# Four decode heads of an mLSTM layer in one block, and w_out loaded during the last prompt head

## The chip, the cores and the metric

The kernel runs on all 8 cores of one Trainium2 chip. Each core gets one prompt of 2048 tokens and 16 of the 128 decode samples, and there is no exchange between cores. The metric is the time of the slowest core in device microseconds. Engines are named PE (matrix products), PEld (its weight loads), DVE (vector), ACT (scalar), POOL (GpSimd) and SP (sync; here it only issues transfers and holds barriers).

## The reference, cut to what matters

One layer: norm, one combined projection, four mLSTM heads and a short convolution side by side, their concatenation times w_out, then an MLP and a gated embedding. For a decode sample the mLSTM step has length one, and what one head computes is:

```python
scores = (q . k) * dm                      # dm, dec, emt: per sample and head, computed earlier
num    = scores * v + dec * (q @ C)        # C: 128 x 128 state of this sample and head
den    = scores + dec * (q . n)
h      = num / max(abs(den), emt)
h      = h * rsqrt(mean(h*h) + EPS) * mh_norm * sigmoid(og)
C_new  = dec * C + dm * outer(k, v)
n_new  = dec * n + dm * k
...
x = x + concat(mLSTM, conv) @ w_out        # prompt tiles and samples alike
```

Per core that is 16 samples by 4 heads, with 4 x 16 states of 128 x 128 in float32: 1 MB (1.05 million bytes) per head in and out.

## The kernel before

One program is written by `build`. A small scheduler, `Sched`, keeps one list of operations per engine. Each engine runs its list strictly in the order in which the code emitted it; dependencies follow from names in `reads` and `writes` and become semaphore waits, with a transfer counted as done when it has landed. A transfer is an operation of the engine that issues it, so an issue that has to wait stops everything behind it on that engine. `S.barrier` is an SP operation that waits for everything named in an old region.

Prompt part: x stays in SBUF as 17 tiles, 16 of 128 tokens and one of the 16 samples. The normed input lies transposed in `hT`. The four heads run one after the other (loop at L678): projections out of `hT`, chunk states and k/q projections interleaved (`pass12`, `fm_proj`), then a loop over 16 chunks in which ACT makes an exponential (L772), POOL masks it (`affine_select`, L775), DVE multiplies it into the scores (L782) and PE uses it. After this come the head's normalization on DVE (to L822), transposes on PE (L829) and copies into `mixT`.

The stage of the change begins with the barrier behind head 3 and ends with the barrier ahead of the MLP (L989). In it:

- w_out is loaded in two column halves by POOL, with a cast to bf16 (L857).
- `load_state(h)` issues from SP the states of head h (L864, 1 MB), n (L866) and the decay broadcast to all partitions (L867). There are two buffers, `sChb`; heads 0 and 1 are loaded at the start, 2 and 3 behind `sample_head(0)` and `sample_head(1)`.
- `out_proj(t)` multiplies tile t of `mixT` by w_out (2 x 8 products of 512 columns, through the helper `mm_group` at L403); DVE adds the result into x (L877), then ACT squares the tile for the next norm (`norm_sq`, L322).
- `sample_head(h)` does one decode head. First the small operations on 16 partitions up to the denominator (L891 to L905). PE multiplies q into the 16 states with one-column float32 products (L910); ACT copies out and PE transposes (L915). DVE forms and normalizes the output (L917 to L931, with one POOL power at L927), PE transposes it back (L934). Then n is updated, wv = dm * v is written to DRAM (L945) and read back broadcast to all partitions (L946, 1 MB, one buffer). 16 updates of the state follow, each an ACT scale (L951) and a DVE multiply-add (L953) through two small buffers, and the store (L956).
- The loop at the end runs four tiles, then one head, four times, and then the tile of the samples.

The 8 PSUM banks are handed out in turn, one for each result of PE, so PE can run up to 8 results ahead of DVE.

## Time and profile before

| what | value |
|---|---|
| median of 2 runs | 1338.73 us (1335.51 to 1341.96) |
| the profiled execution's own time | 1344.76 us |
| its span (slowest core, core 0) | 1343.2 us |
| spans of the 8 cores | 1316.1 to 1343.2 us |
| PE, DVE, ACT, POOL busy | 972.4, 669.5, 414.5, 119.6 us |
| w_out issued / next stage's first weight load issued | 558.56 / 718.05 us |

How to read the rows of the next section. In a row of a timeline the numbers are start and duration in us, then engine, line, operation, what is written and read, and how many instructions the row merges; the bracket holds the idle time of that engine ahead of it and who ended it. A row of the chain in time has start, duration and what the chain ran through. A row of windows has the stretch and its length, then the busy time of PE, PEld, DVE, ACT and POOL with the count of instructions that touch the stretch, then the mean granted clock of PE as a share of 2.4 GHz, the busy share of the DMA engines and GB/s. In answers on one line or tile, three durations are minimum, median and maximum in ns. PE durations are those of one pipelined product, so they overlap: the pace is the distance of the starts.

### The profile page before, as it was taken

Reading aid. Unit: us, or ns where it says so; the run is one execution under the profiler, and the core shown is the slowest. Engines: PE = TensorE matmul, PEld = TensorE weight load, DVE = VectorE, ACT = ScalarE, POOL = GpSimd, SP = SyncE. Lnnn points to the kernel's source line nnn. Section 1 sums busy time; section 2 is a strip of 40 time slices with the busy share of each in tenths; the row PEclk is TensorE's granted clock in tenths of the full one; section 3 lists DMA queues with packets and bytes.
Section 4 is the critical chain, followed back from the end, with each engine's and each line's share of the span. In section 5 each row is a group of like instructions: output and inputs, shape, how many; then the busy total and the mean of one; then the engine's idle time right before and its main releaser. Section 6 shows DMA issues by size and latency. Waiting matters only on the chain.

```text
span 1343.2 us, 19219 instructions; the slowest of 8 cores (1316.1 to 1343.2 us)
## 1 busy us (share of the span) xinstructions
PE 972.4 (72%) x5305; PEld 489.4 (36%) x5384; DVE 669.5 (50%) x1351; ACT 414.5 (31%) x962; POOL 119.6 (9%) x177
## 2 busy tenths in 40 slices
PE   1315990946738386066762899999999999997796
PEld 0312440523324142033432444444444444444442
DVE  1312761253453635425444474737566574656597
ACT  4711220452524435013335403030211202046554
POOL 1110101012020201100002100000000000001132
PEclk9557995977959687577775899999999999998798
DMA  8026675207013010333326472222312121000033
GB/s 252 2 7 47 25 48 48 24 3 63 3 30 34 7 28 3 60 68 95 96 95 114 61 117 55 40 57 41 55 32 33 32 32 32 1 2 1 1 126 128
DMA packets 85436, 67.08 MB, mean 50 GB/s; under 512 B 43634, under 2 KB 73090, under 8 KB 84818
## 3 DMA queue, kind: packets, MB, share of 16 engines
q0 software_dynamic: 46096, 28.86, 18.7%
q1 hardware_dynamic: 39234, 36.98, 10.7%
q8 instruction: 46, 0.75, 0.2%
q14 instruction: 60, 0.49, 0.2%
HBM read 81.63 MB, written 13.08 MB: 71 GB/s over the span
## 4 chain that ended last, share of the span: by engine, by line
PE 64%; DMA 12%; DVE 10%; issue 6%; ACT 5%; SPq 1%; POOL 1%; DVEq 0%; ACTq 0%; POOLq 0%
PE psum L403 59%; DMA arena<-w_in 4%; PE psum L363 3%; DMA arena<-w_out 2%; ACT arena L350 2%; DMA arena<-wvscr 1%; DMA arena<-nmix 1%; DMA arena<-pp 1%; ACT arena L793 1%; DVE arena L953 1%; DVE arena L877 1%; ACT arena L951 1%; DVE arena L782 1%; DVE arena L796 1%; SPq L294 1%
## 5 line engine op out<-in xcount | busy, mean ns | idle before, releaser
L403 PE MATMUL psum<-arena 128*128 128x512 bf16 (+6 forms) x4509 | 885.1, 351 | 100.4 <-DMA arena<-w_in 50.0
L403 PEld LDWEIGHTS psum<-arena 128*128 128x128 bf16 (+1 forms) x4588 | 411.5, 100 | 555.5 <-issue 149.2
L1059 DVE TENSOR_TENSOR arena<-arena,psum 128x512 f32<-128x512 f32 (+1 forms) x272 | 185.7, 686 | 45.9 <-PE psum L403 42.1
L1046 ACT ACTIVATE arena<-psum 128x512 f32<-128x512 f32 (+1 forms) x160 | 78.8, 513 | 355.9 <-PE psum L403 354.2
L1048 DVE TENSOR_TENSOR arena<-arena,psum 128x512 bf16<-128x512 f32 (+1 forms) x160 | 90.6, 583 | 129.2 <-ACT arena L1046 129.2
L363 PE MATMUL psum<-arena 128*128 128x128 bf16 x384 | 42.7, 310 | 96.6 <-ACT arena L350 96.6
L363 PEld LDWEIGHTS psum<-arena 128*128 128x128 bf16 x384 | 39.9, 146 | 99.5 <-issue 99.5
L322 ACT ACTIVATE arena<-arena 128x1024 bf16<-128x1024 f32 (+1 forms) x51 | 53.9, 1056 | 64.4 <-DVE arena L877 49.4
L713 DVE CAST arena<-psum 128x128 bf16<-128x128 f32 x64 | 18.7, 292 | 98.6 <-ACT arena L710 98.6
L829 PE MATMUL psum<-arena 128*128 128x128 bf16 x64 | 7.5, 311 | 70.8 <-DVE arena L822 70.8
L369 DVE TENSOR_SCALAR arena<-psum,arena 128x512 bf16<-128x512 bf16 x48 | 23.0, 483 | 46.0 <-PE psum L363 35.3
L373 ACT ACTIVATE arena<-psum,arena 128x512 bf16<-128x512 bf16 x48 | 32.6, 687 | 33.0 <-PE psum L363 22.6
L748 DVE SCALAR_TENSOR_TENSOR arena<-arena 128x129 f32<-128x129 f32 x64 | 22.5, 352 | 38.9 <-ACT arena L744 36.8
L877 DVE TENSOR_TENSOR arena<-arena,psum 128x512 f32<-128x512 f32 (+1 forms) x34 | 22.5, 684 | 38.1 <-PE psum L403 35.8
L951 ACT ACTIVATE arena<-arena 128x128 f32<-128x128 f32 x64 | 22.4, 394 | 61.9 <-DVE arena L953 61.7
L775 POOL TENSOR_SCALAR_AFFINE_SELECT arena<-arena 128x128 f32<-128x128 f32 x64 | 18.7, 292 | 249.0 <-ACT arena L772 247.6
L953 DVE SCALAR_TENSOR_TENSOR arena<-arena 128x128 f32<-128x128 f32 x64 | 20.6, 352 | 39.1 <-DMA arena<-wvscr 29.8
L787 PE MATMUL psum<-arena 128*128 128x129 bf16 x64 | 17.0, 266 | 30.4 <-DVE arena L782 29.5
L597 DVE TENSOR_TENSOR arena<-arena,psum 128x512 f32<-128x512 f32 x16 | 11.0, 688 | 45.6 <-PE psum L403 45.6
L710 ACT ACTIVATE arena<-psum 128x128 bf16<-128x128 f32 x64 | 17.7, 277 | 51.6 <-PE psum L403 51.5
L595 ACT ACTIVATE arena<-psum 128x512 f32<-128x512 f32 x16 | 9.6, 597 | 76.2 <-PE psum L403 76.2
L829 PEld LDWEIGHTS psum<-arena 128*128 128x128 bf16 x64 | 6.5, 145 | 71.8 <-issue 71.8
(169 smaller groups left out, 710.3 us busy)
## 6 DMA issues: line engine op xcount, KB each, us to landing
arena<-xp SPq DMA_DIRECT2D x16, 512.0 KB, 12.2
arena<-w_up POOLq DMA_DIRECT2D x8, 1024.0 KB, 9.5
arena<-w_down POOLq DMA_DIRECT2D x8, 1024.0 KB, 9.4
yp<-arena SPq DMA_DIRECT2D x16, 512.0 KB, 2.6
arena<-w_in POOLq DMA_DIRECT2D x28, 256.0 KB, 19.2
arena<-gscr SPq DMA_DIRECT2D x4, 1024.0 KB, 18.6
arena<-wvscr SPq DMA_DIRECT2D x4, 1024.0 KB, 4.8
sCo<-arena SPq DMA_DIRECT2D x4, 1024.0 KB, 5.1
```

The lines of the kernel that those rows point to most:

```text
L322: S.op('act', lambda e, t=t, r=r: e.activation(out=junk_ap[0:r, :], in_=x_sb[0:r, t, :], func=AF.Square, accum_out=ss[0:r, t:t + 1]), read ...
L350: S.op('act', lambda e, t=t, r=r, i=i, buf=buf: e.activation(out=buf[0:r, i, :], in_=x_sb[0:r, t, :], func=AF.Copy, scale=rstd[0:r, t:t + 1]),
L363: inst = e.transpose(out=Pb(b)[:, i * 128:(i + 1) * 128], in_=buf[:, i, kc * 128:(kc + 1) * 128], identity=identb)
L369: S.op('dve', lambda e, b=b, kc=kc, dst=dst: e.tensor_scalar(out=dst, in0=Pb(b)[:, 0:512], scalar1=gcol[:, j, kc:kc + 1], scalar2=None, op ...
L373: S.op('act', lambda e, b=b, kc=kc, dst=dst: e.activation(out=dst, in_=Pb(b)[:, 0:512], func=AF.Copy, scale=gcol[:, j, kc:kc + 1]), reads= ...
L403: inst = e.matmul(out_ap, l, r, start=(i == 0), stop=(i == n - 1))
L877: S.op('dve', lambda e, b=b, t=t, r=r, nb=nb: e.tensor_tensor(out=x_sb[0:r, t, nb * 512:(nb + 1) * 512], in0=x_sb[0:r, t, nb * 512:(nb + 1 ...
L951: S.op('act', lambda e, b_=b_, i2=i2: e.activation(out=tmpC[i2], in_=sCh[:, b_, :], func=AF.Copy, scale=dbc[:, b_:b_ + 1]), reads=[SC, ('d ...
L953: S.op('dve', lambda e, b_=b_, i2=i2: e.scalar_tensor_tensor(out=sCh[:, b_, :], in0=wvbc[:, b_, :], scalar=kTs[:, b_:b_ + 1], in1=tmpC[i2] ...
L1046: S.op('act', lambda e, b=b, rt=rt, ncol=ncol: e.activation(out=rt[:, 0:ncol], in_=Pf(b)[:, 0:ncol], func=AF.Relu), reads=[PSR(b)], writes ...
L1048: S.op('dve', lambda e, b=b, rt=rt, ncol=ncol, i2=i2, fc=fc, cs=cs: e.tensor_tensor(out=hid[i2][:, fc, cs], in0=rt[:, 0:ncol], in1=Pf(b)[: ...
L1059: S.op('dve', lambda e, b=b, t=t, r=r, nb=nb: e.tensor_tensor(out=x_sb[0:r, t, nb * 512:(nb + 1) * 512], in0=x_sb[0:r, t, nb * 512:(nb + 1 ...
```

## The change

There are two parts. First, w_out is loaded into the place of `hT`, which is free once head 3 has made its projections. The issue stands on POOL ahead of head 3's chunk loop; `out_proj` now also names `hT` as read, and the squares of `norm_sq` go to a buffer of their own. Second, the decode heads are no longer done one by one. All four states are loaded at once into four buffers, and `sample_head` becomes three pieces: `sample_A` (denominator, q times C, transposes) and `sample_B` (output, n, wv) work on all four heads in one block with operations four times as long, and `sample_C(h)` (broadcast of wv, state update, store) is done per head, with two wv buffers. The places among the tiles are new as well.

```diff
+            wo = A.bf16(o_ht, [8, D])
+            def load_wo():
+                for half in range(2):
+                    S.op('pool', lambda e, half=half: e.dma_start(out=wo[:, :, half * 512:(half + 1) * 512],
+                                                                  in_=w_out.rearrange("(kc p) n -> p kc n", p=128)[:, :, half * 512:(half + 1) * 512]),
+                         writes=[('wo', half)] + [('hT', kc, g) for kc in range(8) for g in range(5)], dma=True)
...
+                if h == 3:
+                    load_wo()
                 sb_ = {}; pvb = {}
                 for i in range(NT + 2):
...
-            sChb = [A.f32(A.alloc(2048), [16, 128]) for i in range(2)]
-            wvbc = A.f32(o_wbuf, [16, 128])
+            sC4 = [A.f32(A.alloc(2048), [16, 128]) for i in range(4)]
+            wvb = [A.f32(o_wbuf, [16, 128]), A.f32(NW - 2048, [16, 128])]
...
+            for h in range(4):
+                S.op('sp', lambda e, h=h: e.dma_start(out=sC4[h], in_=sC[:, h, :, :].rearrange("b k v -> k b v")),
+                     writes=[('sC4', h)], dma=True)
...
-                norm_sq(t, hT[:, 0, 0:1024], [('hT', 0, 0), ('hT', 0, 1)])
+                norm_sq(t, sqjunk, ['sqjunk'])
...
+            def sample_A():
+                S.op('dve', lambda e: e.tensor_scalar(out=q4, in0=q4, scalar1=QSCALE, scalar2=None, op0=ALU.mult), reads=ZS, writes=['zq'])
...
+                def qc(e, bq=bq):
+                    for h in range(4):
+                        for b_ in range(NS):
+                            col = h * NS + b_
+                            inst = e.matmul(Pf(bq)[:, col:col + 1], sC4[h][:, b_, :], qTs_all[:, h, b_:b_ + 1], start=True, stop=True)
                     return inst
+                S.op('pe', qc, reads=[('sC4', h) for h in range(4)] + [('qTs', h) for h in range(4)], writes=[PSR(bq)])
+                S.op('act', lambda e, bq=bq: e.activation(out=qCT4, in_=Pf(bq)[:, 0:64], func=AF.Copy), reads=[PSR(bq)], writes=['qCT4'])
...
+            def sample_B(bq2):
+                S.op('dve', lambda e: e.tensor_tensor(out=t1, in0=t1, in1=bc(s_dec), op=ALU.mult),
+                     reads=['t1p', 's_dec'], writes=['t1a'])
...
+                S.op('pe', trh4, reads=['hms4', 'identb'], writes=[PSR(bq3)])
...
+                S.op('sp', lambda e: e.dma_start(out=wvscr.rearrange("h b v -> b h v"), in_=t1), reads=['wv'], writes=['wvscr'], dma=True)
+            def sample_C(h):
+                wi_ = h % 2
+                S.op('sp', lambda e: e.dma_start(out=wvb[wi_], in_=bass.AP(tensor=wvscr_t, offset=h * NS * 128,
+                                                                            ap=[[0, 128], [128, NS], [1, 128]])),
+                     reads=['wvscr'], writes=[('wvb', wi_)] + [('wbuf', wi_, jj) for jj in range(4)], dma=True)
                 for b_ in range(NS):
                     i2 = b_ % 2
+                    S.op('act', lambda e, b_=b_, i2=i2: e.activation(out=tmpC[i2], in_=sC4[h][:, b_, :], func=AF.Copy, scale=dbc4[:, h, b_:b_ + 1]),
+                         reads=[('sC4', h), 'dbc4', 'qCT4'], writes=[('tmpC', i2)])
+                    S.op('dve', lambda e, b_=b_, i2=i2: e.scalar_tensor_tensor(out=sC4[h][:, b_, :], in0=wvb[wi_][:, b_, :],
+                                                                               scalar=kTs_all[:, h, b_:b_ + 1], in1=tmpC[i2], op0=ALU.mult, op1=ALU.add),
+                         reads=[('wvb', wi_), ('kTs', h), ('tmpC', i2)], writes=[('sC4n', h, b_)])
+                S.op('sp', lambda e: e.dma_start(out=sCo[:, h, :, :].rearrange("b k v -> k b v"), in_=sC4[h]),
+                     reads=[('sC4n', h, b_) for b_ in range(NS)], dma=True)
...
-            for h in range(4):
-                for t in range(4 * h, 4 * h + 4):
-                    out_proj(t)
-                sample_head(h)
-                if h + 2 < 4:
-                    load_state(h + 2)
+            for t in range(0, 4):
+                out_proj(t)
+            bq2_ = sample_A()
+            for t in range(4, 9):
+                out_proj(t)
+            sample_B(bq2_)
+            for t in range(9, 13):
+                out_proj(t)
+            sample_C(0)
+            sample_C(1)
+            for t in range(13, 16):
+                out_proj(t)
+            sample_C(2)
+            sample_C(3)
             out_proj(16)
```

How the order moves on three engines, from the last transposes of head 3 on. PE before, through the first head of the stage (L403 is the projection of four tiles, L910 q times the states, L915 and L934 the two transposes):

```order
L829 MATMUL psum<-arena 128x128 x16
L403 MATMUL psum<-arena 128x512 x64
L910 MATMUL psum<-arena 128x1 x16
L915 MATMUL psum<-arena 16x128
L934 MATMUL psum<-arena 128x16
```

PE now, through the whole stage (L918 is q times the states, L927 and L957 the transposes):

```order
L839 MATMUL psum<-arena 128x128 x16
L403 MATMUL psum<-arena 128x512 x64
L918 MATMUL psum<-arena 128x1 x64
L927 MATMUL psum<-arena 16x128 x4
L403 MATMUL psum<-arena 128x512 x80
L957 MATMUL psum<-arena 128x16 x4
L403 MATMUL psum<-arena 128x512 x112
L403 MATMUL psum<-arena 16x512 x16
```

The four short blocks of one-column products have become one of 64, behind the first four tiles; behind the second transposes, all the remaining tiles stand in one row.

DVE before, from the end of one head into the next (L943 is wv, L953 the state update, L877 the eviction of a tile into x, L891 and L893 the next head's first operations):

```order
L943 TENSOR_SCALAR arena<-arena 16x128
L953 SCALAR_TENSOR_TENSOR arena<-arena 128x128 x16
L877 TENSOR_TENSOR arena<-arena,psum 128x512 x8
L891 TENSOR_SCALAR arena<-arena 16x128
L893 TENSOR_TENSOR arena<-arena 16x128
```

DVE now, from wv (L968) to the end of the stage (L887 is the eviction, L980 the state update):

```order
L968 TENSOR_TENSOR arena<-arena 16x512
L887 TENSOR_TENSOR arena<-arena,psum 128x512 x8
L980 SCALAR_TENSOR_TENSOR arena<-arena 128x128 x32
L887 TENSOR_TENSOR arena<-arena,psum 128x512 x6
L980 SCALAR_TENSOR_TENSOR arena<-arena 128x128 x32
L887 TENSOR_TENSOR arena<-arena,psum 16x512 x2
```

The updates, 16 at a time ahead of each four tiles before, stand in two rows of 32 near the end, with the evictions of three tiles between them.

SP before, through the first head (loads of sC, sn and the decay for two heads, then store of n, wv out, wv broadcast, state store):

```order
L864 DMA arena<-sC 128x16x128
L866 DMA arena<-sn 16x128
L867 DMA arena<-dscr 128x16
...
L942 DMA sno<-arena 16x128
L945 DMA wvscr<-arena 16x128
L946 DMA arena<-wvscr 128x2048
L956 DMA sCo<-arena 128x16x128
```

SP now, the whole stage up to the second broadcast's store (the last two heads repeat the pair L973, L983):

```order
L872 DMA arena<-sC 128x16x128 x4
L874 DMA arena<-sn 16x512
L876 DMA arena<-dscr 128x64
L967 DMA sno<-arena 16x512
L969 DMA wvscr<-arena 16x4x128
L973 DMA arena<-wvscr 128x2048
L983 DMA sCo<-arena 128x16x128
L973 DMA arena<-wvscr 128x2048
L983 DMA sCo<-arena 128x16x128
```

All four state loads stand first, and the broadcast of each further head stands behind the store of the head before it.

## Rows read from the trace of the kernel before

**Rows 1.** The page, part 4, the chain by line, shares of the span.

```profile
PE psum L403 59%; DMA arena<-w_in 4%; PE psum L363 3%; DMA arena<-w_out 2%; ACT arena L350 2%; DMA arena<-wvscr 1%; DMA arena<-nmix 1%; DMA arena<-pp 1%; ACT arena L793 1%; DVE arena L953 1%; DVE arena L877 1%; ACT arena L951 1%; DVE arena L782 1%; DVE arena L796 1%; SPq L294 1%
```

**Rows 2.** Windows of the stage: length, busy us by engine, clock, DMA.

```profile
558.00:584.00 26.00, 3.19 (x7) 1.02 (x8) 0.69 (x1) 0.00 (x0) 1.82 (x2) 0.50 0.90 163
...
607.40:637.10 29.70, 20.14 (x97) 10.51 (x99) 15.47 (x47) 10.42 (x26) 0.55 (x1) 0.79 0.34 108
...
696.20:718.00 21.80, 5.81 (x16) 1.81 (x16) 7.38 (x23) 6.22 (x16) 0.00 (x0) 0.58 0.29 98
```

**Rows 3.** Timeline of PE from head 3's end to the last tile.

```profile
579.47 3.19 PE L403 MATMUL psum<-arena 128*128 128x512 bf16 x7 [22.40 <-DMA arena<-w_out]
...
598.24 3.63 PE L910 MATMUL psum<-arena 128*128 128x1 f32 x32
...
602.46 0.37 PE L915 MATMUL psum<-arena 128*16 128x128 f32 x1 [0.59 <-ACT arena L929]
...
637.12 1.89 PE L403 MATMUL psum<-arena 128*128 128x512 bf16 x4
639.22 14.63 PE L403 MATMUL psum<-arena 128*128 128x512 bf16 x58 [0.22 <-issue]
...
684.22 4.21 PE L910 MATMUL psum<-arena 128*128 128x1 f32 x32
```

**Rows 4.** The chain in order of time: start, us, what.

```profile
559.50 24.66 DMA arena<-w_out
...
611.24 5.64 DMA arena<-wvscr
...
670.56 4.75 DMA arena<-wvscr
...
711.89 5.09 DMA sCo<-arena
```

**Rows 5.** Timeline of all engines: last reads of hT, POOL, a state store.

```profile
522.87 0.17 ACT L700 ACTIVATE arena<-psum 128x16 f32<-128x16 f32 x1
...
523.46 0.58 POOL L775 TENSOR_SCALAR_AFFINE_SELECT arena<-arena 128x128 f32<-128x128 f32 x2 [52.97 <-ACT arena L772]
...
558.56 1.82 POOL L857 DMA_DIRECT2D arena<-w_out  x2 [8.59 <-SPq L63]
...
624.85 0.40 SPq L956 DMA_DIRECT2D sCo<-arena  x1
```

**Rows 6.** Windows of 1 us in the last head's q times C.

```profile
686.00:687.00 1.00, 1.00 (x11) 1.00 (x10) 0.83 (x2) 1.00 (x2) 0.00 (x0) 1.00 0.98 296
687.00:688.00 1.00, 1.00 (x7) 1.00 (x6) 0.87 (x2) 0.69 (x2) 0.00 (x0) 0.54 0.79 235
```

**Rows 7.** L910 in 657 to 661, at half clock.

```profile
L910 PE MATMUL psum<-arena x21: 352/352/352, 656.7 to 660.9; 128*128 128x1 f32 x21
```

**Rows 8.** Timeline of DVE in the small operations; a 2048-element one (all engines).

```profile
552.76 2.29 DVE L822 SCALAR_TENSOR_TENSOR arena<-arena 128x2048 bf16<-128x2048 bf16 x1
...
606.29 0.14 DVE L928 TENSOR_SCALAR arena<-arena 16x1 f32<-16x1 f32 x1 [0.81 <-POOL arena L927]
606.54 0.27 DVE L930 TENSOR_SCALAR arena<-arena 16x128 f32<-16x128 f32 x1
606.91 0.28 DVE L931 SCALAR_TENSOR_TENSOR arena<-arena 16x128 bf16<-16x128 f32 x1
```

**Rows 9.** L953, the state update, in 616 to 625.

```profile
L953 DVE SCALAR_TENSOR_TENSOR arena<-arena x16: 347/352/354, 617.0 to 623.9; 128x128 f32<-128x128 f32 x16
```

**Rows 10.** Groups by line in 558 to 718.

```profile
L877 DVE TENSOR_TENSOR arena<-arena,psum 128x512 f32<-128x512 f32 (+1 forms) x34 | 22.5, 684 | 38.1 <-PE psum L403 35.8 <-DVE arena L877 2.2
...
L322 ACT ACTIVATE arena<-arena 128x1024 bf16<-128x1024 f32 (+1 forms) x17 | 18.0, 1056 | 49.4 <-DVE arena L877 49.4
```

**Rows 11.** Windows of 2 us while one head's state loads.

```profile
634.00:636.00 2.00, 0.00 (x0) 0.00 (x0) 0.83 (x5) 0.00 (x0) 0.55 (x1) 0.50 1.02 287
```

**Rows 12.** Tile sC, issue to landing of the four state loads.

```profile
DMA to landing us min/median/max: 6.4/7.5/15.1
```

More of the change, by code:

```diff
@@ L855, in build @@
-            qCT = A.f32(A.alloc(16), [16]); ssm = A.f32(A.alloc(16), [16]); hms = A.bf16(A.alloc(64), [128])
-            for half in range(2):
-                S.op('pool', lambda e, half=half: e.dma_start(out=wo[:, :, half * 512:(half + 1) * 512],
-                                                              in_=w_out.rearrange("(kc p) n -> p kc n", p=128)[:, :, half * 512:(half + 1) * 512]),
-                     writes=[('wo', half)], dma=True)
-            mix_all = lambda g: [('mixT', k, g) for k in range(8)]
@@ L870, in out_proj @@
+            S.op('sp', lambda e: e.dma_start(out=dbc4.rearrange("p h b -> p (h b)"),
+                                             in_=bass.AP(tensor=dscr_t, offset=0, ap=[[0, 128], [1, 4 * NS]])),
+                 reads=['dscr'], writes=['dbc4'], dma=True)
             def out_proj(t):
@@ L908, in qc @@
                 def qc(e, bq=bq):
-                    for b_ in range(NS):
-                        inst = e.matmul(Pf(bq)[:, b_:b_ + 1], sCh[:, b_, :], qTs[:, b_:b_ + 1], start=True, stop=True)
-                    return inst
-                S.op('pe', qc, reads=[SC, ('qTs', h)], writes=[PSR(bq)])
-                S.op('act', lambda e, bq=bq: e.activation(out=qCT, in_=Pf(bq)[:, 0:16], func=AF.Copy), reads=[PSR(bq)], writes=['qCT'])
+                    for h in range(4):
+                        for b_ in range(NS):
+                            col = h * NS + b_
+                            inst = e.matmul(Pf(bq)[:, col:col + 1], sC4[h][:, b_, :], qTs_all[:, h, b_:b_ + 1], start=True, stop=True)
@@ L923, in sample_head, with trq4 @@
-                S.op('dve', lambda e: e.tensor_tensor(out=t0, in0=t1, in1=t1, op=ALU.mult), reads=['hm_s', 'qn'], writes=['st0c'])
-                S.op('dve', lambda e: e.tensor_reduce(out=sc(6), in_=t0, axis=AX.X, op=ALU.add), reads=['st0c'], writes=['ss_s'])
+                def trq4(e, bq2=bq2):
+                    for h in range(4):
+                        inst = e.transpose(out=Pf(bq2)[0:NS, h * 128:(h + 1) * 128], in_=qCT4[:, h * NS:(h + 1) * NS], identity=identf)
+                    return inst
@@ new lines, in sample_B @@
+                S.op('pe', trh4, reads=['hms4', 'identb'], writes=[PSR(bq3)])
+                for h in range(4):
+                    S.op('dve', lambda e, bq3=bq3, h=h: e.tensor_scalar(out=mixT[:, h, SEQ:TC], in0=Pb(bq3)[:, h * NS:(h + 1) * NS],
+                                                                        scalar1=mhcol[:, h:h + 1], scalar2=None, op0=ALU.mult),
+                         reads=[PSR(bq3), 'mhcol'], writes=[('mixT', h, 4)])
+                S.op('dve', lambda e: e.tensor_tensor(out=t0, in0=k4, in1=bc(s_dm), op=ALU.mult), reads=ZS + ['s_dm', 'ss_s'], writes=['t0d'])
@@ L967, in build @@
+            for t in range(0, 4):
[12 more added lines that the diff above has]
+            sample_C(3)
             out_proj(16)
+            dbg('mixT3', mixT, [128, 8, TC], [('mixT', k, g) for k in range(8) for g in range(5)])
```

122 lines of the change are left out of this document (52 added, 70 removed).

## The prediction

> **What bounds the kernel now.** I read the page's chain first: 59% of the span is L403, the matrix products [rows 1]. The change leaves those of the heads, the MLP and the last stage alone. It touches one issue in head 3 and the stage between two SP barriers: from about 558.2, just ahead of the w_out issue at 558.56 [rows 5], to 717.2, just behind the last store's landing at 711.89 + 5.09 [rows 4], so 159.0 us of the 1343.2. All times below are those of core 0, the slowest, in the profiled execution.
>
> The windows of that stage [rows 2] show three different limits. At first the DMA engines are 0.90 busy and PE does 3.19 us of work in 26: it waits 22.40 us for w_out [rows 3]. Then come cycles of some 30 us, one per head, in which PE is busy 20 us, DVE 15 and ACT 10, so nothing is the bound by itself; they take turns. The last 21.8 us hold only 5.81 us of PE work.
>
> The order of time shows the turns. 64 products of four tiles run on PE for 16.7 us from a cold start (637.12 to 653.85 [rows 3]). Under them DVE holds their evictions back, because it stands in the state update of the head before: the broadcast of wv lands 4.75 to 5.64 us after its issue [rows 4], then 16 updates take from 617.0 to 624.3, 7.3 us [rows 9]. Only then come the evictions, and then the small decode operations, for which PE waits. So in the old order three of the four updates have PE work above them; the fourth and the store behind it (5.09 us, [rows 4]) make the tail.
>
> **The change, step by step.** I follow the new order from the barrier to the next one and add up.
>
> *Prefetch.* POOL issues both halves of w_out once the last product that reads hT in head 3 is through; its result is read at 522.87 [rows 5]. The issues take 1.82 us [rows 5], and the 16 affine selects of head 3 stand behind them; the first started at 523.46 and would now start near 524.6. On the path: +1.2 us, with 0 (if slack in the chunk pipeline takes it up) and 1.8 as bounds. The load, even at the 24.66 us it took beside the state loads [rows 4], lands by 549, under the rest of head 3. Without that cover the part after the barrier would come back, 22.4 us at most. So the projections start at 559.4.
>
> *Tiles 0 to 3:* 64 products from a cold start, 16.5 us, to 575.9.
>
> *State loads.* PE next wants all four, 4.19 MB, instead of one. One landed in 6.4 us at best [rows 12], and a load of this kind moved at 287 GB/s [rows 11], 3.65 us per 1.05 MB: 559.4 + 6.4 + 3 x 3.65 = 576.8, a wait of 0.9. Bounds: none (575.9), and 163 GB/s, the mean of the first window [rows 2], with the load's own start and landing some 586, +9.
>
> *q times C.* 64 products, 128 PE instructions since each runs as two. At full clock 32 took 3.63 us [rows 3], 0.113 each; at half clock one started every 0.21 us (656.7 to 660.9 in 20 steps [rows 7]). All full is 14.5 us, all half 26.9. Rows decide between them: the one of head 3 began at 684.22 right behind dense products, PE stayed busy for every microsecond, and still the granted clock fell from 1.00 to 0.54 in the one from 687 on [rows 6], so from 2.4 to 1.2 GHz after about 3 us. I take 2 us at full rate (18 instructions) and 110 at 0.21: 25.1, to 601.9. The first and the last of the old four took 3.63 and 4.21 [rows 3]: they were over, or nearly, when the clock fell.
>
> The Trainium skill (TensorE: Matmul & The Clock Gate, Part 1) says that the clock follows how busy PE has been and that activity releases the throttle. By that sentence alone a busy block would stay at 2.4 GHz and the step would be 14.5 us; the row at 687 speaks against it. It is a rival below.
>
> *Copy and four transposes:* the single one ended 1.0 us after its block (601.87 to 602.83 [rows 3]); 1.4, to 603.3. PE no longer waits here for DVE, whose first part has all of the block above it. *Tiles 4 to 8:* 80 products. 80/64 of 16.5 would be 20.6, but the cold start is paid once; 20.0, to 623.3.
>
> *The batched small operations.* Ahead of the transposes of the result stand one eviction (0.68, [rows 10]), eight operations of 512 elements, two of 4, a POOL power. 128 elements took 0.28 us and 2048 took 2.29 [rows 8], so 512 take 0.68 by a straight line. 0.68 + 8 x 0.68 + 2 x 0.14 + 0.81 for POOL + ten gaps of 0.1 [rows 8] = 8.2, and 0.8 for the four transposes and hops: 9.0, to 632.3. It is one PE wait where there were four. *Tiles 9 to 12:* 16.5, to 648.8. Meanwhile DVE writes wv and its first broadcast lands; about 5 + 2 + 5.6 us, so under these 16.5. If that cover were gone, it would cost what is over.
>
> *The updates.* Eviction 0.7, the square of tile 12 on ACT (1.06 [rows 10]), one ACT scale and hops: 2.7; then update 0, 7.3: 658.8. Now the order on SP matters. The broadcast of head h+1 is queued behind the store of head h, which waits for the last update of h. Nothing loads ahead although there are two buffers. From the last update (617.0 to 623.9 and 0.35 for the last one) to the store's issue it is 0.6 us [rows 5, 9]. The trace has no load right behind a store. Below: the load lands as if alone, 0.45 for its turn and 4.75 [rows 4], 5.2. Above: one whole after the other, 5.09 + 5.64 = 10.7. A load beside other transfers landed in 15.1 instead of 6.4 [rows 12], so they share; I take the store's landing plus the load's data, 5.09 + 3.65 = 8.7, and 9.2 to 9.3 with the hop. Three times 9.2 + 7.3 is 49.5: 708.3. The evictions of tiles 13 to 15 (6 x 0.7) fit in the second gap. PE ends the last 64 products by about 665 (16.5 more at most) and stands idle through the rest. Last store: 0.6 + 5.09 + 0.2, 714.2. The eviction and square of tile 16 end before.
>
> The Trainium skill (DMA: Bandwidth & Descriptors, Queues, rings and completion order) says that each DMA engine takes the descriptors of one ring in order, which speaks against issuing the load behind a store of the same queue. By it the gap would be the upper half of these bounds; no run here has shown it.
>
> **Sum.** 714.2 against 717.2: -3.0 us. The prefetch takes 22 us away and the batching three of four PE waits, but the half clock in the long block (10.6 over full) and the four updates, now in a row with no PE work above three of them and a bare load before each, give nearly all of it back. The execution of this trace took 1344.8 (1343.2 and 1.6 around it); the median of the two runs is 1338.7. From the median: 1336.
>
> **Rivals.** (a) The broadcasts land as if alone: three gaps of 5.8 instead of 9.3, -10.5 more, 1325. For it: the engines moved it fast when free. Against: the store is in flight at that moment every time. (b) The long block stays at full clock, 14.5 instead of 25.1: -10.6, also 1325. Against it stands [rows 6]. (c) Slower: the four state loads land late and hold PE behind tile 3. At 163 GB/s it is +9, so -3 becomes +6, 1345. It decides from 579.8 on: a landing 3 us later than I reckon eats the gain. For it: all are wanted at once, and the cores load at nearly the same time. Against: that low rate was measured beside the casting w_out load, which is gone from there. (d) The change does not do what it says: w_out still holds the first tile. It would have to land 9 us later than its worst; up to +22, 1358.
>
> **How the numbers follow.** Forecast 0.58, its own range 1328 to 1342 (the free terms, and runs that lie 3 us either side of their median). (a) 0.15, (b) 0.06, (c) 0.14, (d) 0.02; 0.05 for (a) and (b) together or anything else. The range takes in (a), (b) and most of (c): 1321 to 1345. 2%, about what a measurement of this kernel can tell from no change, is 27 us: to be faster by that, (a) and (b) together (-24) would need a little more, 0.04; slower by that needs (d) and (c) at once or something not seen here, 0.03; within, 0.93.
>
> **What would show it.** First product right after the barrier: the prefetch. A long block of 128 instructions near 25 us with a granted clock of 0.5 in most of it, and one PE gap of 9 us before the small transposes. Then four groups of 16 updates of 7.3 us, the later three each behind a wait of about 9 us for wvscr, with PE empty. I am wrong if the wait for sC is over 4 us, if the block keeps its clock, or if the gaps between the updates are near 6.

## The result, and the profile after

The changed kernel takes 1360.0 us (median of 11 runs, 1353.1 to 1373.6) against 1340.6 for the kernel before (10 runs beside it). The ratio is 1.0151, with a 95% interval from 1.0106 to 1.0197, so it is slower by 1.1 to 2.0%, about 20 us. The prediction was 1336 and at most 1345. The profiled execution took 1374.2 us, because its slowest core, core 2, had lost 24 us to core 0 before it came to anything that the change moves (its first issue of w_out is at 539.6, that of core 0 at 515.1). Rows below are therefore of core 0, the core that the rows of before come from, and what is said of sizes is given over all eight cores.

The page's chain by line, of the slowest core (that is core 2), has w_out in it as before and looks much like [rows 1], but for w_in, which is loaded ahead of the change (7%, where core 0 had 4%):

```profile
PE psum L403 57%; DMA arena<-w_in 7%; PE psum L363 3%; PE psum L918 2%; DMA arena<-wvscr 2%; ACT arena L350 2%; DMA arena<-nmix 1%; DMA arena<-w_out 1%; DMA arena<-pp 1%; ACT arena L978 1%; DVE arena L980 1%; ACT arena L803 1%; SPq L294 1%; DVE arena L792 1%; DMA arena<-sC 1%
```

That w_out still stands in the chain, at 1% where it had 2%, is the first sign. The timeline of all engines at the place where the prefetch was put (start, duration, engine, line, what; the bracket is the idle time ahead and who ended it) shows where:

```profile
515.11 0.94 POOL L670 DMA_DIRECT2D arena<-w_out  x1 [52.51 <-PE psum L403]
515.44 0.33 SPq L810 DMA_DIRECT2D pC<-arena  x1
515.87 0.38 SPq L811 DMA_DIRECT2D pn<-arena  x1
...
532.88 0.87 POOL L670 DMA_DIRECT2D arena<-w_out  x1 [16.83 <-DMA arena<-w_out]
533.76 0.54 POOL L785 TENSOR_SCALAR_AFFINE_SELECT arena<-arena 128x128 f32<-128x128 f32 x2
534.16 0.53 DVE L792 TENSOR_TENSOR arena<-arena,psum 128x128 bf16<-128x128 f32 x2 [18.86 <-POOL arena L785]
...
534.71 0.27 PE L797 MATMUL psum<-arena 128*128 128x129 bf16 x1 [20.08 <-DVE arena L792]
```

POOL issues the first half of w_out at 515.11 and then waits 16.83 us for that half to land before it issues the second. The 16 affine selects of head 3 are queued behind it; DVE waits for them, and PE for DVE: 18.86 and 20.08 us of idle engines. The reason is in the code, in the line that the diff moved: both halves name every `hT` tile in `writes`. For the scheduler the second half overwrites what the first half wrote, so it has to wait until that has landed. In the kernel before the two halves wrote into a place of their own and named only `('wo', half)`, and both were issued in one go [rows 5].

Over the eight cores the first affine select comes 15.9 to 24.4 us behind the first issue, 19.9 on the mean; the forecast had 1.8.

The stage behind the barrier, timeline of PE, answers to [rows 3]:

```profile
568.92 15.97 PE L403 MATMUL psum<-arena 128*128 128x512 bf16 x62 [1.52 <-SPq L63]
586.89 27.31 PE L918 MATMUL psum<-arena 128*128 128x1 f32 x128 [2.00 <-DMA arena<-sC]
614.77 1.01 PE L927 MATMUL psum<-arena 128*16 128x128 f32 x4 [0.57 <-ACT arena L921]
616.01 18.08 PE L403 MATMUL psum<-arena 128*128 128x512 bf16 x78 [0.22 <-issue]
642.65 0.25 PE L957 MATMUL psum<-arena 16*128 16x16 bf16 x4 [8.56 <-DVE arena L951]
642.83 30.66 PE L403 MATMUL psum<-arena 128*128 128x512 bf16 x126
```

Here the order is as the prediction drew it: the first product right behind the barrier, one long block, one wait for the small operations, and PE done at 673.5 with 60 us of the stage to go. What fills those 60 us is told by the chain in order of time (start, us, what), where [rows 4] had 4.75 and 5.64 for the same load:

```profile
669.52 0.40 SPq L983
670.22 10.72 DMA arena<-wvscr
...
688.73 0.39 SPq L983
689.28 10.05 DMA arena<-wvscr
...
706.85 0.39 SPq L983
707.33 9.64 DMA arena<-wvscr
```

L983 is the store of a head's state; the load of the next head's wv stands right behind it. Over the eight cores these 24 loads land 7.4 to 10.7 us after their issue, 8.5 on the mean (core 0 is the worst). In the kernel before the same load took 4.2 to 5.6, 4.7 on the mean of 30 such rows.

To compare kernels I use two lengths, as means over the eight cores: **wait**, from the first issue of w_out to the first affine select of head 3, and **stage**, from the issue of the first state load to the issue of the next phase's first weight load. In the kernel before the stage is 156.9, in the changed one 158.9.

### The profile page after: what moved, and what is told of

Its sections match the earlier page's. It is cut to its first block, busy times and chain, and to the rows that moved or that the text cites. A ratio compares the mean times of both kernels' runs of the same rounds, so it can differ in the third digit from the quotient of the medians.

```text
span 1372.5 us, 19190 instructions; the slowest of 8 cores (1340.8 to 1372.5 us)
## 1 busy us (share of the span) xinstructions
PE 979.7 (71%) x5384; PEld 496.4 (36%) x5384; DVE 662.4 (48%) x1288; ACT 415.3 (30%) x957; POOL 118.6 (9%) x174
## 4 chain that ended last, share of the span: by engine, by line
PE 64%; DMA 14%; DVE 8%; issue 6%; ACT 5%; SPq 2%; POOL 1%; DVEq 0%; POOLq 0%; ACTq 0%
PE psum L403 57%; DMA arena<-w_in 7%; PE psum L363 3%; PE psum L918 2%; DMA arena<-wvscr 2%; ACT arena L350 2%; DMA arena<-nmix 1%; DMA arena<-w_out 1%; DMA arena<-pp 1%; ACT arena L978 1%; DVE arena L980 1%; ACT arena L803 1%; SPq L294 1%; DVE arena L792 1%; DMA arena<-sC 1%
## 5 line engine op out<-in xcount | busy, mean ns | idle before, releaser
L403 PE MATMUL psum<-arena 128*128 128x512 bf16 (+5 forms) x4588 | 885.1, 350 | 81.4 <-DMA arena<-w_in 59.7
L403 PEld LDWEIGHTS psum<-arena 128*128 128x128 bf16 (+1 forms) x4588 | 410.5, 99 | 538.1 <-issue 128.5
L1080 ACT ACTIVATE arena<-psum 128x512 f32<-128x512 f32 (+1 forms) x160 | 78.8, 513 | 353.7 <-PE psum L403 353.7
L363 PE MATMUL psum<-arena 128*128 128x128 bf16 x384 | 42.5, 309 | 136.0 <-ACT arena L350 136.0
L322 ACT ACTIVATE arena<-arena 128x1024 bf16<-128x1024 f32 (+1 forms) x51 | 53.9, 1056 | 68.7 <-DVE arena L887 52.6
L797 PE MATMUL psum<-arena 128*128 128x129 bf16 x64 | 16.9, 264 | 49.0 <-DVE arena L792 48.3
L887 DVE TENSOR_TENSOR arena<-arena,psum 128x512 f32<-128x512 f32 (+1 forms) x34 | 23.1, 686 | 56.9 <-PE psum L403 56.2
L980 DVE SCALAR_TENSOR_TENSOR arena<-arena 128x128 f32<-128x128 f32 x64 | 20.8, 351 | 33.7 <-DMA arena<-wvscr 23.3
L1128 ACT ACTIVATE arena<-psum 128x512 f32<-128x512 f32 (+1 forms) x34 | 20.3, 597 | 41.4 <-PE psum L403 41.4
L350 ACT ACTIVATE arena<-arena 128x1024 bf16<-128x1024 f32 (+1 forms) x27 | 29.5, 1135 | 9.7 <-POOL arena L341 9.7
```

Of the source, the lines that this page charges most:

```text
L322: S.op('act', lambda e, t=t, r=r: e.activation(out=junk_ap[0:r, :], in_=x_sb[0:r, t, :], func=AF.Square, accum_out=ss[0:r, t:t + 1]), read ...
L350: S.op('act', lambda e, t=t, r=r, i=i, buf=buf: e.activation(out=buf[0:r, i, :], in_=x_sb[0:r, t, :], func=AF.Copy, scale=rstd[0:r, t:t + 1]),
L363: inst = e.transpose(out=Pb(b)[:, i * 128:(i + 1) * 128], in_=buf[:, i, kc * 128:(kc + 1) * 128], identity=identb)
L403: inst = e.matmul(out_ap, l, r, start=(i == 0), stop=(i == n - 1))
L887: S.op('dve', lambda e, b=b, t=t, r=r, nb=nb: e.tensor_tensor(out=x_sb[0:r, t, nb * 512:(nb + 1) * 512], in0=x_sb[0:r, t, nb * 512:(nb + 1 ...
L980: S.op('dve', lambda e, b_=b_, i2=i2: e.scalar_tensor_tensor(out=sC4[h][:, b_, :], in0=wvb[wi_][:, b_, :], scalar=kTs_all[:, h, b_:b_ + 1] ...
```

## The experiments

**The wait taken away.** Only the first half names `hT`; the second stands behind it in the same queue and needs no wait of its own.

```diff
-    writes=[('wo', half)] + [('hT', kc, g) for kc in range(8) for g in range(5)], dma=True)
+    writes=[('wo', half)] + ([('hT', kc, g) for kc in range(8) for g in range(5)] if half == 0 else []), dma=True)
```

> The changed kernel, but only the first half of the w_out load names hT as written; the second half names its own place alone, so it no longer waits for the landing of the first. Theory A (the wait of POOL between the two halves, 16.8 us in the trace of the changed kernel, holds the 16 affine selects of head 3 and is the loss): both halves are issued within 2 us, the first affine select starts about 1 us after the last product that reads hT, head 3 gets back 16 to 18 us, and the time falls from about 1360 to about 1343. Theory B (the batched decode order is the loss, and the POOL wait is hidden): no change, 1358 to 1360.

> The kernel of x1_free_second_half once more, for a closer time. Theory 'GpSimd's wait is on the path with its whole length': 14 to 20 us below the changed kernel's 1360, 1340 to 1346. Theory 'only half of it': 1350 to 1354.

The timeline of POOL in the second of the two (core 0):

```profile
515.63 1.82 POOL L670 DMA_DIRECT2D arena<-w_out  x2 [52.29 <-PE psum L403]
517.45 0.55 POOL L785 TENSOR_SCALAR_AFFINE_SELECT arena<-arena 128x128 f32<-128x128 f32 x2
```

Both issues in 1.82 us, then the selects: what the forecast had written. The wait falls from 19.9 to 1.8 us. The stage stays as long, 158.9 and 159.7. The time is 1.0097 of the kernel before (1.0048 to 1.0147) in the first measurement and 1.0026 (0.9989 to 1.0063) in the second, 1346.9 us. By the second, the wait costs 1.0151 - 1.0026, 1.25% or 17 us; by the first only 7, which its interval does not tell from nothing.

The traces price it more closely than the times. SP's first state load opens the stage (core 0; first the changed kernel, then this one):

```profile
568.62 6.48 SPq L872 DMA_DIRECT2D arena<-sC  x3
```

```profile
552.21 11.41 SPq L872 DMA_DIRECT2D arena<-sC  x4
```

From the first issue of w_out to this one it is 53.5 us (515.11 to 568.62) against 36.6 (515.63 to 552.21): 16.9 us more, and the wait is 16.8 us longer. On all eight cores the stretch is 36.6 to 36.7 with the halves free and 50.8 to 59.2, 54.8 on the mean, with the halves waiting. So the whole wait, 18 us on the mean, reaches the start of the stage, and the stage does not get shorter for it.

**The same wait on a kernel without the later stalls.** y1_broadcasts_ahead (below) and this one differ in the one line above and nothing else.

> y1_broadcasts_ahead with the second half of w_out waiting for the first again, as in the changed kernel: the two kernels differ in that wait alone, and both have a stage without waits for the broadcasts. Theory 'GpSimd's wait is on the path with its whole length': the affine selects of head 3 start 14 to 23 us behind the first issue instead of 1.8, and the kernel takes 13 to 20 us longer than y1_broadcasts_ahead, 1334 to 1341. Theory 'the later stage takes it up' (w_out is landed at a time when the stage's other loads no longer wait, or the stage runs at another clock): under 6 us longer, 1327 or less.

```profile
518.21 0.94 POOL L670 DMA_DIRECT2D arena<-w_out  x1 [53.49 <-PE psum L403]
541.79 0.87 POOL L670 DMA_DIRECT2D arena<-w_out  x1 [22.64 <-DMA arena<-w_out]
```

The timeline of its POOL shows the wait again, and the time is 1344.2 us (ratio 1.0003, 0.9971 to 1.0035) against 1321.0 (0.9826, 0.9731 to 0.9921): 23 us, where I had expected 13 to 20. The stages are equal, 137.5 and 137.4, and the stretch from the first issue to the stage is 56.3 us on the mean against 36.6. The wait is on the path here too.

**The parts apart.** The old order of the decode heads with w_out loaded under head 3, once with the halves waiting as in the change and once free; and the batched heads with w_out loaded behind the barrier.

```diff
 # kernel before + prefetch (x2 as in the change, x3 with the line above)
+                if h == 3:
+                    load_wo()
                 sb_ = {}; pvb = {}
 # changed kernel without it (x4)
-                if h == 3:
-                    load_wo()
```

> The kernel before with the prefetch of w_out exactly as in the change (both halves name hT) and nothing else: the decode heads stay one by one. Theory A: the POOL wait costs about 18 us in head 3 and the prefetch gives 22 us back behind the barrier, so -4 us against before, about 1336. Theory B: the prefetch is all gain, -21 us, about 1319.

> The kernel before with the prefetch, the second half not waiting for the first, and nothing else. Both theories: the wait for w_out behind the barrier (22.4 us) is gone, POOL's two issues cost 1 to 2 us in head 3, so about -20 us, 1320. If it is less, the load itself is late or disturbs head 3.

> The changed kernel without the prefetch: w_out is loaded behind the barrier as before, beside the four state loads; the decode heads are batched. Theory A: head 3 is as before; the stage of the changed kernel, 164 us with w_out already there, gets a wait of 20 to 22 us for w_out in front, less what the state loads no longer cost, so about 183 us against 159, +24 us, about 1364. Theory B: the same stage, and all of the loss of the change: +40 us or more, 1380.

| kernel | order of heads | w_out | wait | stage | ratio to before |
|---|---|---|---|---|---|
| before | one by one | behind the barrier | | 156.9 | 1 |
| x2 | one by one | under head 3, halves wait | 17.3 to 23.9 | 136.3 | 0.998 (0.995 to 1.001) |
| x3 | one by one | under head 3, free | 1.8 | 136.0 | 0.990 (0.981 to 0.999) |
| x4 | batched | behind the barrier | | 185.3 | (trace only) |
| after | batched | under head 3, halves wait | 19.9 | 158.9 | 1.0151 (1.0106 to 1.0197) |
| x1b | batched | under head 3, free | 1.8 | 159.7 | 1.0026 (0.9989 to 1.0063) |

x4's four executions took from 1374.5 to 1510 us, too far apart for a ratio; its stage can be read. x3 gains less time than the 20 us that I had expected (0.990), but its interval reaches there. The stages nearly add up: the prefetch takes 21 us off in the old order and 26 in the new, and batching adds 24 with the prefetch and 28 without. So prefetch and batching cancel, and the wait is what is left over: -21 + 24 + 18 = +21, with +20 measured. In time the wait has now been priced by four comparisons, the first two of them with the same kernel: 7 (after and x1), 17 (after and x1b), 23 (z1 and y1) and 11 us (x2 and x3), 15 on the mean, beside 18 to 20 in the traces. All have one sign, but only the second and third are clear of zero by their intervals. The last three agree with 18, the first does not quite. The traces carry the size, then: the wait reaches the stage in full on every core, and the stage is as long with it as without.

**Why batching costs 24 us: the loads.** Each broadcast of wv is issued one head earlier, ahead of the store that it stood behind, on the same queue and into the same two buffers.

```diff
+            bcast(0)
+            bcast(1)
             sample_C(0)
+            bcast(2)
             sample_C(1)
+            bcast(3)
```

> The changed kernel with the second half of w_out free of the first (as x1_free_second_half), and the broadcasts of wv issued ahead of the stores: on SP the order is wv 0, wv 1, store 0, wv 2, store 1, wv 3, store 2, store 3, on the same two buffers. Nothing else moves. Theory 'load behind the store': each of the three waits of VectorE between two heads' updates (10 to 12 us for wvscr) is the broadcast standing behind the store; issued ahead, updates 1 and 2 start right behind the updates before them, and update 3, whose buffer comes free when update 1 ends, finds its load landed or nearly so. Three gaps of 10 to 11.5 fall to under 1, under 1 and some 2: the stage (first state load issued to the first load of the next phase) falls by 25 to 28 us on the same core. Theory 'shared engines': a broadcast of 1 MB and a store of 1 MB go through the same 16 DMA engines whatever their order, so what is taken from the gaps comes back at the stage's end, where stores 1 to 3 stand behind one another; then it falls by 8 to 12.

SP's timeline (core 0):

```profile
630.20 0.97 SPq L973 DMA_DIRECT2D arena<-wvscr  x2
649.57 0.39 SPq L986 DMA_DIRECT2D sCo<-arena  x1
650.11 1.58 SPq L973 DMA_DIRECT2D arena<-wvscr  x1
657.57 0.39 SPq L986 DMA_DIRECT2D sCo<-arena  x1
658.11 1.74 SPq L973 DMA_DIRECT2D arena<-wvscr  x1
```

The loads are no quicker for it: broadcasts 2 and 3 still stand behind a store, and of heads 1 to 3 the recorded ones land in 7.6 to 10.8 us. But they lie under the updates of the head before, DVE waits for no broadcast any more on any core, and the stage falls from 159.7 to 137.4, by 22 us; the ratio is 0.9826 (0.9731 to 0.9921). I had expected 25 to 28: the evictions of tiles 13 to 15, which lay in the second wait, now lie open. This is between the two theories and near the first.

**Queue or engines?** The same loads at the same moments, issued by POOL's queue instead of SP's.

```diff
-  S.op('sp', lambda e: e.dma_start(out=wvb[wi_], ...), reads=['wvscr'], ...
+  S.op('sp' if h == 0 else 'pool', lambda e: e.dma_start(out=wvb[wi_], ...),
+       reads=['wvscr'] + ([('sC4n', h - 1, b_) for b_ in range(NS)] if h else []), ...
```

> x1_free_second_half with the broadcasts of heads 1 to 3 issued by GpSimd's queue, each at the moment it is issued now, when the last update of the head before is through, so that it and the store start together as before but on two queues. Theory 'order of one queue': the load no longer stands behind the store of its queue, and the waits of VectorE between two heads fall from 10 to 11.5 us to about 6 to 7 (an issue by GpSimd of 1 us and a landing of 5 to 5.6); the stage falls by 10 to 13 us. Theory 'shared engines': 2 MB have to pass the same 16 DMA engines either way and the load gets half of them; the waits stay at 9 to 11 us and the time that of x1_free_second_half.

The chain in order of time, core 0 of this kernel:

```profile
657.05 8.15 DMA arena<-wvscr
...
673.85 7.44 DMA arena<-wvscr
...
689.27 7.80 DMA arena<-wvscr
```

Over the eight cores the load lands in 7.4 to 9.7 us, 8.2 on the mean, against 7.6 to 11.5, 8.8 on the mean, in x1b; the stage is 159.3 against 159.7, the ratio 1.0051 (1.0012 to 1.0090). A load beside a store takes nearly as long from another queue: of the 4.1 us that it is longer than alone, the other queue takes 0.6 back. "Shared engines" fits, and the stores say the same: in x1b those with a load beside them take 5.6 to 7.5 us, the last one, with none, 5.1. No run has this load alone from POOL's queue, so how much of the 8.2 us is that queue's own is not shown. What helps is to issue the load at another time, not from another place.

**The long block.** q times C in four blocks of one head, one behind every second tile.

```diff
-            for t in range(0, 4):
-                out_proj(t)
-            bq2_ = sample_A()
+            for t in range(0, 8):
+                out_proj(t)
+                if t % 2 == 1:
+                    sample_q(t // 2)          # 16 of the 64 products
```

> The changed kernel with the second half of w_out free of the first, and the 64 products q times C cut into four blocks of 16 (one head each), one behind every second tile of the projection (tiles 1, 3, 5, 7); the transposes follow behind tile 7 and the batched small operations behind tile 8, as before. Theory 'a long block of one-column products loses the clock': the blocks are short and dense products stand between them, so each of them takes 3.6 to 4.2 us as the first and last block did in the kernel before, 14.5 to 17 together instead of 25.4 to 27.3, and the stage falls by 9 to 12 us. Theory 'it falls all the same': the clock falls at the second or third block and the dense products behind it pay for it; the four blocks take 22 or more together, and the stage falls by at most 4.

PE's timeline, and the windows of its last three blocks (length, busy us of PE, PEld, DVE, ACT and POOL, clock, DMA share, GB/s):

```profile
559.70 4.82 PE L918 MATMUL psum<-arena 128*128 128x1 f32 x32
...
573.41 3.63 PE L918 MATMUL psum<-arena 128*128 128x1 f32 x32
...
583.80 3.63 PE L918 MATMUL psum<-arena 128*128 128x1 f32 x32
...
594.20 3.63 PE L918 MATMUL psum<-arena 128*128 128x1 f32 x32
```

```profile
573.40:577.00 3.60, 3.60 (x33) 3.59 (x33) 2.94 (x5) 1.15 (x2) 0.00 (x0) 1.00 0.00 0
583.80:587.40 3.60, 3.60 (x33) 3.58 (x33) 0.69 (x1) 1.15 (x2) 0.00 (x0) 1.00 0.00 0
594.20:597.80 3.60, 3.60 (x33) 3.54 (x31) 0.69 (x1) 1.15 (x2) 0.00 (x0) 1.00 0.00 0
```

15.7 us for the four, at a granted clock of 1.00 in three of them (in the first it falls, to 0.73 on the mean), where the changed kernel's one block shows, in its windows of core 0:

```profile
588.00:590.00 2.00, 2.00 (x11) 2.00 (x11) 1.61 (x6) 0.00 (x0) 0.00 (x0) 0.50 0.00 0
...
600.00:614.00 14.00, 14.00 (x67) 14.00 (x67) 0.00 (x0) 0.00 (x0) 0.00 (x0) 0.50 0.00 0
```

On core 0 that block begins behind a wait of 2.00 us for sC. The fall does not hang on the wait: in x4, w_out is late, the states are there, and the block begins right behind dense products. PE's timeline and windows of x4 (core 0):

```profile
595.77 23.24 PE L913 MATMUL psum<-arena 128*128 128x1 f32 x128
```

```profile
595.80:599.80 4.00, 4.00 (x38) 4.00 (x37) 3.27 (x6) 1.15 (x2) 0.00 (x0) 1.00 0.02 4
599.80:600.80 1.00, 1.00 (x9) 1.00 (x8) 0.81 (x4) 0.00 (x0) 0.00 (x0) 0.72 0.00 0
...
602.00:619.00 17.00, 17.00 (x80) 16.92 (x80) 0.00 (x0) 0.00 (x0) 0.00 (x0) 0.50 0.00 0
```

With PE busy from the start the clock falls some 4 us into the block there, and the block still takes 23.2 to 23.7 us over the cores.

The stage of y2 falls to 148.5, by 11, and the ratio is 0.9942 (0.9893 to 0.9992). Not all of the 11 is the clock. In x1b PE waits 3.1 us on the mean for the four states, and the block takes 25.4; here the first block wants the state of one head and waits on no core, and the four take 15.4 together. That is 13 us; the loads between the updates, each 0.5 us longer here, take more than 1 of it back.

**Both, and all.** z2 joins the last two edits. y3 also computes wv at the start of the stage and spreads the 64 updates, five behind each tile from tile 3 on, over four buffers for the broadcasts.

```diff
+            for t in range(16):
+                out_proj(t)
+                if t in (1, 3, 5, 7):
+                    sample_q(t // 2)
+                ...
+                if t >= 3:
+                    while nu < min(64, 5 * (t - 2)):
+                        upd(nu); nu += 1
```

> The edits of y1_broadcasts_ahead and y2_qC_by_head together (with the second half of w_out free). Theory 'two prices that add': the long block costs 11 to 12 us (64.2 us of TensorE from the barrier to the small operations against 53.2 in y2_qC_by_head) and the waits for the broadcasts 22 to 24, so the stage falls to 125 or 126 us on the core where y1 has 136.5, and the time to 1309 to 1313. Theory 'one covers the other' (the state loads or the stores become late when TensorE is quicker): the stage stays above 131.

> Three things together on the changed kernel with the second half of w_out free of the first: q times C by head as in y2_qC_by_head, wv computed and broadcast at the start of the stage into four buffers, and the 64 updates of the state spread over the tiles, five behind each from tile 3 on, with the small operations behind tiles 9 and 12. Theory 'the order of the updates is what batching lost': VectorE has some 30 us of updates, 25 of evictions and 9 of small operations and TensorE 66 of dense products and 15 of q times C, all of which can lie beside one another except at the hand-overs: the stage falls from about 160 to 85 to 95 us, the time to 1270 to 1285. Theory 'VectorE and the queues keep it serial': evictions wait behind updates and stores behind evictions; the stage stays at 120 or more, the time at 1310 or more.

z2's stage is 126.7, 10.7 below y1's: the prices add. (On its core 3 the clock falls in all four short blocks, to 0.78 to 0.82, and the stage there is 134.2.) Its time is 1311.2 us, 0.9756 (0.9698 to 0.9814). y3 takes 1284.3 us, 0.9578 (0.9483 to 0.9673): the fastest here, and faster than both kernels of the study. Its stage is 102.7, 8 more than I had hoped at most. Its PE timeline ends (core 0)

```profile
602.69 13.98 PE L403 MATMUL psum<-arena 128*128 128x512 bf16 x63
616.60 0.25 PE L980 MATMUL psum<-arena 16*128 16x16 bf16 x4
616.79 5.35 PE L403 MATMUL psum<-arena 128*128 128x512 bf16 x23
622.97 3.61 PE L403 MATMUL psum<-arena 128*128 128x512 bf16 x16 [0.82 <-DVE arena L906]
627.58 5.61 PE L403 MATMUL psum<-arena 128*128 128x512 bf16 x24 [1.00 <-DVE arena L906]
```

so PE waits 0.8 to 1.0 us for evictions (L906), which stand in DVE's list among the updates, and the 8.56 us ahead of the transposes (L957 in the changed kernel, L980 here) are gone. PE is through at 633.2, and what is left of the stage, to 655, is updates, evictions and the last stores.

**Why the first half of w_out lands so late.** The stores of head 3's state (pC, and pn in 128 pieces of 4 bytes) are issued at 515.44 and 515.87, right behind the first half. Here they stand behind the chunk loop and wait for the head's normalization (`rsb`); the halves still wait for one another.

```diff
-                S.op('sp', lambda e, h=h, jf=jf: e.dma_start(out=pC[h], in_=Cst[jf][:, 0:128]), reads=[('Cst', jf)], dma=True)
...
+                if h == 3:
+                    S.op('sp', lambda e, h=h, jf=jf: e.dma_start(out=pC[h], in_=Cst[jf][:, 0:128]), reads=[('Cst', jf), 'rsb'], dma=True)
... (and the same for pn)
```

> The changed kernel with the stores of the state pC and pn of head 3 (pn is 128 pieces of 4 bytes) put behind the row sums' broadcast of the last chunk, so that they are issued after the affine selects and not in the microsecond behind the first half of w_out. The two halves of w_out still wait for one another. Theory 'the small stores slow the first half': without them it lands in 8 us or so instead of 14 to 23, GpSimd's wait falls to that, and the kernel is 6 to 12 us faster than the changed one. Theory 'all eight cores load at once' (or the load's own make): the first half still takes 14 us or more and the time is that of the changed kernel.

Timeline of POOL, core 0:

```profile
514.02 0.94 POOL L670 DMA_DIRECT2D arena<-w_out  x1 [52.43 <-PE psum L403]
524.34 0.87 POOL L670 DMA_DIRECT2D arena<-w_out  x1 [9.38 <-DMA arena<-w_out]
```

POOL's wait falls from 14.1 to 22.6 us over the cores to 7.8 to 10.5. So the small stores are what made the load slow; how they do it is not shown. That the cores load together is hardly the reason: in the changed kernel core 2 issues its first half at 539.6, 15 us or more behind every other core by the cores' own starts, and it still takes 17.2 us, while here cores 0, 1 and 5 issue theirs at 511.6 to 514.0 and need 8.3 to 9.7. Of the 9.4 us that head 3 gains, the time keeps 3 (1356.7 us, ratio 1.0128, 1.0081 to 1.0176; by the intervals it could be none or all). In the trace the stage is 162.8 instead of 158.9. Of these 3.9 us, 2.4 is a longer wait of PE for sC (4.6 on the mean, 2.2 in the changed kernel), and 1.5 lies between the updates. The small stores are now issued some 10 us ahead of the state loads (552.17 and 562.03 on core 0); that they are what makes the states late is likely and not shown.

## Why the prediction was wrong

**The step that failed: the prefetch.** "The issues take 1.82 us [rows 5], and the 16 affine selects of head 3 stand behind them", with 1.8 as the upper bound. The queue was seen and the selects behind it were seen; each of the two issues was taken as one that waits for nothing but the reads of `hT`. The second waits for the landing of the first, since both name all of `hT` as written, and the landing is 14 to 23 us. The selects came 18 us later than forecast (19.9 against 1.8 behind the first issue), so about +19 stands in place of +1.2; in time the four comparisons give 7 to 23 us for it, 15 on the mean. No rival held this case. (d) names 1358, close to what was measured, but for w_out not being there at the barrier; that would have been luck. The signs of being wrong lay all in the stage, and on the mean of the cores none of them came. The miss was there to be read: the diff shows the `writes` of both halves, and the rule that a write waits for the last write, until it has landed, is the scheduler's. I asked which instructions stand behind the issue, and not what the issue itself waits for.

The cover itself was right: w_out was there at the barrier on every core, and without it the stage is 26 us longer (185.3 against 158.9), where I had 22.4.

**The stage, term by term** (means over the cores). The wait for sC was 2.2 instead of 0.9. The long block took 26.4 instead of 25.1; the clock did fall, to 0.50 within 0.1 to 2.2 us of its start, although PE and PEld were busy for every microsecond from there on. So rival (b), the block at full clock, is out. By the sentence of the Trainium skill (TensorE: Matmul & The Clock Gate, Part 1) that activity releases the throttle, the block would have kept or won the full clock; the windows above show 0.50 through it, in x4 too, where PE had no wait ahead. The small operations: 8.56 against 9.0. From the first product to the first update 92.4 against 92.1. From the start of one head's updates to the next 16.7 against 16.5, as large on the mean as forecast: the load landed in 8.5 and I had 8.7. On core 0, with 10 us, it is 18.3, 5 us more over three. So rival (a), loads as fast as alone, is out, and the upper end of that term, 10.7, is reached by one load alone (10.72, core 0). The size was right in part by luck: the sum let the store land in the 5.09 us that it takes alone and put the load's data behind it, but beside a load the stores took 5.6 to 7.3. The two slow each other. The Trainium skill (DMA: Bandwidth & Descriptors, Queues, rings and completion order) put the gap into the upper half of its bounds by the order of the ring; the trace agrees on the size (8.5 between 5.2 and 10.7), but with the load on another queue, behind no store of its own, it was still 8.2. From the end of the last update to the next stage's first weight load it is 8.75 us on every core, where before had 7.1 to 7.3; the sum had 6.7, and why the tail grew was not settled.

Together the forecast's stage, in the lengths used here, is 155.6 (559.4 to 714.2, and 0.8 to the issue); it came out at 158.9 on the mean and 164.6 on core 0, of whose 9 us 5 are the loads, 2 the block and 2 the tail. Another 3 us lie in the measure: the forecast set 155.6 against core 0's 159.9, and the mean before is 156.9. So of the 23 us between forecast (-3) and result (+20) 18 belong to the one step that I had bounded at 1.8, and the rest to terms whose sizes were off by 1 to 2 us each and to the spread of the cores. With the wait taken away the change comes near the forecast, 0.998, without reaching it: 1.0026 (0.9989 to 1.0063) in the closer measurement of that kernel, 1.0097 in the other.

**The reason behind the sum was right:** "the half clock in the long block (10.6 over full) and the four updates, now in a row with no PE work above three of them and a bare load before each, give nearly all of it back". Batching costs 24 us in the stage; the loads are worth 22 and the long block 11 (with the wait for all four states in it), more than the whole. That batching also saves what it was meant to, three of four waits of PE, fits this and was not measured by itself. With these two edits, z2, the batched order has a stage of 126.7, below the 136.0 of the old order with the same prefetch.

## What to carry to other kernels

Where a transfer is split into pieces, look at what each piece declares as written: under a scheduler like this one, two pieces that name the same tiles wait for one another's landing, and everything that is queued behind the second issue waits with them. When loops are batched, each transfer that lay under another iteration's work has to be issued anew at a time when nothing waits for it; a load that started together with a store of the same size took nearly twice as long here (8.2 to 8.8 us against 4.7), from either queue. Batch what is small (the operations on 16 partitions), and leave what is long spread among the dense work.

## What the runs showed of the hardware

- The load of 1 MB of wv lands in 4.2 to 5.6 us with no store of its size beside it (before), in 7.4 to 11.5 right behind a store of 1 MB on its queue (after, x1, x1b), and in 7.4 to 9.7 when the two come from two queues (z3). The stores take 5.6 to 7.5 us beside such a load and 5.1 alone (x1b).
- The first half of w_out (1 MB) took 14 to 23 us with the small stores (one of them in 128 pieces of 4 bytes) issued right behind it (after), and 8 to 11 without (y4).
- One-column float32 products: 32 instructions behind dense products take 3.63 us where the granted clock stays at 1.00 (most blocks of y2), and 4.3 to 4.8 where it falls in them (the first block of y2 on six cores of eight, and all four on core 3 of z2). 128 in a row take 25.4 to 27.3 us behind a wait of 0.9 to 4.5 us (after) and 23.2 to 23.7 without one (x4), with PE busy all the time and the clock at 0.50 for most of it.
